# Layer norms as factors on the projections' outputs, and fewer tokens behind the second attention, in a two-layer decoder trunk

**Profiler page.** One profiled execution on the slowest core, in us unless ns is written; L12 is line 12 of the kernel. 1 busy time (PEld: TensorE's weight loads), 2 busy tenths in 40 slices (PEclk: granted clock), 3 DMA queues, 4 the chain that ended last, 5 costly groups with the idle time before them and its releaser, 6 DMA issues.

```text
span 1806.8 us, 40662 instructions
## 1 busy us (share of the span) xinstructions
PE 1645.3 (91%) x16938; PEld 1555.7 (86%) x16938; DVE 835.1 (46%) x1268; ACT 837.5 (46%) x1281; POOL 145.9 (8%) x279
## 2 busy tenths in 40 slices
PE   5899479999988999999998999888888899999998
PEld 4899369899778999999998899855668899999998
DVE  3564764443254555555223321366632555555222
ACT  4223513333433677666113577255533567676111
POOL 0021759120000000000000000000000000000000
PEclk8999779999989999999999999989889999999999
DMA  4222000000012223223332122400012133333322
GB/s 109 75 77 64 3 13 4 4 4 4 28 47 70 70 82 93 87 87 100 91 96 64 47 81 82 143 1 0 0 36 82 53 87 93 86 88 106 97 83 76
DMA packets 210862, 113.45 MB, mean 63 GB/s; under 512 B 8032, under 2 KB 207410, under 8 KB 210770
## 3 DMA queue, kind: packets, MB, share of 16 engines
q1 hardware_dynamic: 210162, 109.93, 21.1%
q10 hardware_dynamic: 608, 2.16, 0.3%
HBM read 109.95 MB, written 2.13 MB: 62 GB/s over the span
## 4 chain that ended last, share of the span: by engine, by line
PE 81%; DVE 9%; ACT 5%; issue 3%; DMA 1%; ACTq 0%; DVEq 0%; SPq 0%
PE BK L628 80%; DVE ALL L1589 1%; DVE SS L1589 1%; PE BK L1086 1%; ACT XB L1159 1%; ACT L1159 1%; DVE XNL L1582 1%; ACT PR L1159 1%; DVE PR L1586 1%; DVE QZ L1589 1%; DVE MX L2080 1%; DMA XIN<-in_x_dram 1%; DVE WLO L1582 0%; PE BK L719 0%; DVE ALL L1585 0%
## 5 line engine op out<-in xcount | busy, mean ns | idle before, releaser
L628 PE MATMUL BK<-XNH,WHI 128*128 128x264 f32 x2400 | 504.9, 292 | 51.2 <-DVE XNL L1582 25.2
L628 PE MATMUL BK<-XNH,WLO 128*128 128x264 f32 x2400 | 494.4, 288 | 0.0
L628 PE MATMUL BK<-XNL,WHI 128*128 128x264 f32 x2400 | 494.0, 287 | 0.0
L628 PEld LDWEIGHTS BK<-XNH,WHI 128*128 128x128 f32 x2400 | 381.7, 192 | 59.6 <-issue 41.9
L628 PEld LDWEIGHTS BK<-XNL,WHI 128*128 128x128 f32 x2400 | 378.0, 191 | 0.0
L628 PEld LDWEIGHTS BK<-XNH,WLO 128*128 128x128 f32 x2400 | 377.5, 191 | 0.0
L1582 DVE TENSOR_TENSOR WLO<-RAW,WHI 128x1024 fp32r<-128x1024 f32 (+1 forms) x182 | 236.0, 1298 | 270.1 <-ACT WHI L1159 270.0
L1159 ACT ACTIVATE WHI<-RAW 128x1024 fp32r<-128x1024 f32 (+1 forms) x182 | 202.1, 1112 | 127.4 <-PE BK L628 126.9
L1589 DVE SCALAR_TENSOR_TENSOR CA<-CP,PRM,CA 128x528 f32<-128x528 f32 x176 | 135.3, 769 | 125.4 <-ACT CA L1159 113.5
L1159 ACT ACT_TABLE_LOAD x122 | 156.5, 1283 | 6.4 <-issue 3.6
L628 PE MATMUL BK<-GH,WHI 128*128 128x264 f32 x704 | 143.8, 285 | 0.0
(11 more groups left out here) (259 smaller groups left out, 2031.3 us busy)
## 6 DMA issues: line engine op xcount, KB each, us to landing
RAW<-in_ffn_w_up_dram SPq DMA_DIRECT2D x88, 512.0 KB, 3.9
RAW<-in_ffn_w_down_dram SPq DMA_DIRECT2D x32, 704.0 KB, 4.7
RAW<-in_odd_w_in_dram SPq DMA_DIRECT2D x24, 512.0 KB, 3.8
RAW<-in_even_w_in_dram SPq DMA_DIRECT2D x22, 512.0 KB, 3.9
CB<-cum_dram SPq DMA_DIRECT2D x8, 528.0 KB, 9.0
RAW<-in_even_w_out_dram SPq DMA_DIRECT2D x8, 512.0 KB, 4.2
RAW<-in_odd_w_out_dram SPq DMA_DIRECT2D x8, 512.0 KB, 4.3
XIN<-in_x_dram ACTq DMA_DIRECT2D x4, 512.0 KB, 8.2
```

Of the source, the lines that this page charges most:

```text
L628: return pe.matmul(o, l, r, start=start, stop=stop, skip_group_check=check)
```

**Timings so far.**

- runs: 1808.1, 1808.27, 1812.61 us; median 1808.27
- profiled execution: 1808.54 us, span 1806.8 us
- mean granted TensorE clock: 0.957 of full speed
- TensorE busy: 1645.3 us (91%)
- VectorE, ScalarE busy: 835.1 us (46%), 837.5 us (46%)
- DMA: 113.45 MB, mean 63 GB/s

**Reference program.**

```python
for layer in range(DEPTH):
    hn = rms_norm(h, mix_norm[layer])
    if layer % 2 == 0:
        p = hn @ even_w_in[i]                    # 1024 -> 2816
        mix = concatenate([rwkv7_mix(p[..., :2560], ...), s5_mix(p[..., 2560:], ...)]) @ even_w_out[i]
    else:
        p = hn @ odd_w_in[i]                     # q, k, v and 16 forget columns
        mix = fox_mix(p, ...) @ odd_w_out[i]
    h = h + mix
    x = rms_norm(h, ffn_norm[layer])
    u = depthwise_causal_conv_3(x @ ffn_w_up[layer]) + ffn_conv_b[layer]     # 1024 -> 5632
    gate, val = split(u, 2)
    h = h + (silu(gate) * val) @ ffn_w_down[layer]                            # 2816 -> 1024
return h[:, 16:]

rms_norm(x, gain) = x * rsqrt(mean(x * x, axis=-1) + 1e-6) * gain
```

**Change tried.** The norm's token factor no longer goes into the GEMM's input. The input is H x gain, split into high and low part (x_high on ScalarE, x_low on VectorE) right behind each residual tile; the factor multiplies the GEMM's output while it is taken out of PSUM (scaled, VectorE), for in0, up0, in1, the forget columns and up1. The input's two buffers alternate between GEMMs (XN, YN) so that the next input can be written while the present one is read. For up0, in1 and up1 first_pair is replaced by first_units: unit 0, then unit 1, with the last norm sum behind unit 0's third input tile. The up loops are ordered anew on ScalarE and VectorE. Behind the second attention out1 and up1 compute tokens 12 to 527 in two pieces of 258, and down1 tokens 16 to 527 in one piece of 512. At the start the 16 small loads that the norm needs go ahead of the weights, each block of X has its own semaphore, and the first two weight splits stand ahead of the transposes.

```diff
+        tokens = {"out1": (12, 258, 2), "up1": (12, 258, 2), "down1": (N_META, SEQ, 1)}
+        def pieces(g):
+            t0, w, n = tokens.get(g, (0, HT, 2))
+            return [slice(t0 + w * h, t0 + w * h + w) for h in range(n)]
...
-        x_in = {g: (XNH, XNL) for g in ("in0", "out0", "in1", "out1", "up0", "up1")}
+        x_in = {g: (XNH, XNL) for g in ("in0", "out0", "up1")}
+        x_in.update({g: (YNH, YNL) for g in ("up0", "in1", "out1")})
...
-            for s in range(2):
-                load(order[0], 0, s)
...
+            assert n == N_PRM_ROWS
+            for s in range(2):
+                load(order[0], 0, s)
...
+            def products_of(g, s, k, k0, slot, start, stop):
+                xh, xl = x_in[g]
+                for n, (w, x) in enumerate(((WHI, xh), (WHI, xl), (WLO, xh))):
+                    for h, t in enumerate(pieces(g)):
+                        last = mm(BK[:, 2 * slot + h, 0:t.stop - t.start], w[:, s, k, :], x[:, k0 + k, t],
+                                  start and n == 0, stop and n == 2)
+                return last
...
+            def first_units(g):
+                u0, q0, _, _ = at[g]
+                for s in range(2):
+                    pe.wait_ge(S("w_lo"), u0 + s + 1)
+                    pe.wait_ge(S("ps_free"), q0 + s - 1)
+                    for k in range(KD):
+                        if s == 0:
+                            pe.wait_ge(S("x_lo"), x_ready[g] - KD + k + 1)
+                        last = products_of(g, s, k, 0, s, k == 0, k == KD - 1)
+                        if s == 0 and k == 2:
+                            norm_sum(norm_of[g], KD - 1, 1)
+                    last.then_inc(S("w_used"), 1)
             def first_pair(g):
...
                 for k in range(KD):
                     pe.wait_ge(S("x_lo"), x_ready[g] - KD + k + 1)
+                    if k == KD - 2:
+                        for j in range(KD):
+                            norm_sum(norm_of[g], j, j % 2)
...
-                pe.wait_ge(S("x_in"), 80)
+                pe.wait_ge(S(f"x_in{j}"), 16)
...
+            def x_high(g, k, h_done):
+                if some(h_done):
+                    act.wait_ge(S("ps_free"), h_done)
+                own_wait()
+                t = slice(pieces(g)[0].start, T)
+                fn(x_in[g][0][:, ds(k, 1), t], H[:, ds(k, 1), t], ACT.Copy, scale=PRM[:, ds(GAIN[g] + k, 1)])\
+                    .then_inc(S("x_hi"), 1)
...
+                def body(i):
+                    if some(i):
+                        split(g, i, 1)
+                        conv(i - 1, 1)
+                        high_part(i - 1)
+                    if isinstance(i, int) and i == KF - 1:
+                        split(after[g], 0, 0)
+                    else:
+                        split(g, i + 1, 0)
+                    conv(i, 0)
+                    gate(i)
+                rounds(act, KF, body, first=True)
+                conv(KF - 1, 1)
+                high_part(KF - 1)
...
+            def x_low(g, k):
+                n = norm_of[g]
+                xh, xl = x_in[g]
+                t = slice(pieces(g)[0].start, T)
+                ve.wait_ge(S("x_hi"), KD * n + k + 1)
+                stt(xl[:, ds(k, 1), t], H[:, ds(k, 1), t], PRM[:, ds(GAIN[g] + k, 1)], f32(xh[:, ds(k, 1), t]),
+                    ALU.mult, ALU.subtract).then_inc(S("x_lo"), 1)
+            def scaled(g, o, q, slot):
+                ve.wait_ge(S("w_used"), at[g][0] + q + 1)
+                if not some(q):
+                    ve.wait_ge(S("rms"), 2 * norm_of[g] + 2)
+                tt(kept(g, o), banks(g, 2 * slot), kept(g, RSTS[g][:, :, :]), ALU.mult).then_inc(S("ps_free"), 1)
...
+                def body(i):
+                    if some(i):
+                        split(g, i, 1)
+                        taps(i - 1, 1)
+                        gated(i - 1)
+                    taken(i, 0)
+                    if isinstance(i, int) and i == KF - 1:
+                        split(after[g], 0, 0)
+                    else:
+                        split(g, i + 1, 0)
+                    if some(i):
+                        low_part(i - 1)
+                    taps(i, 0)
+                    taken(i, 1)
+                rounds(ve, KF, body, first=True)
...
+                for u in range(S5_TILES):
+                    scaled("in0", UIN[:, u:u + 1, :], 20 + u, u)
...
-                ts(halves(CUM[0:16, 0, :]), BK[0:16, 4:6, 0:HT], BF[0:16, 0:1], None, ALU.add).then_inc(S("f_rd"), 1)
+                step(tt(halves(CUM[0:16, 0, :]), BK[0:16, 4:6, 0:HT], halves(RST1[0:16, 0, :]), ALU.mult))
+                ts(CUM[0:16, 0, :], CUM[0:16, 0, :], BF[0:16, 0:1], None, ALU.add).then_inc(S("f_rd"), 1)
```

More of the change, by code:

```diff
@@ L147, in decoder_trunk @@
         PRAW = z("PRAW", 6, P)
[L148 to L158, removed]
+        SQ0 = put("SQ0", [P, 2, T], F32, (END - 8 * T) // 32 * 32)
+        z = row(ypos - 4 * 3 * T)
+        SQ1 = z("SQ1", 2, T)
+        RST1 = z("RST1", 1, T)
+        MLP = []
+        for l, start in enumerate((hpos, zpos)):
+            z = row(start)
+            MLP.append([z(f"GH{l}", KF, T, dt=F32R), z(f"GL{l}", KF, T, dt=F32R), z(f"CP{l}", 2, T + 2),
+                        z(f"CA{l}", 2, T), z(f"SG{l}", T), z(f"GT{l}", T)])
+            assert z.pos[0] <= (ypos - 12 * T, END - 4 * T - 32)[l]
+        RST0 = put("RST0", [P, 1, T], F32, zpos + 109568)
+        SQS = {"in0": SQ0, "up0": SQ1, "in1": SQ1, "up1": SQ1}
+        RSTS = {"in0": RST0, "up0": RST1, "in1": RST1, "up1": RST0}
+        GAIN = {"in0": PC_MIX, "up0": PC_FFN, "in1": PC_MIX + KD, "up1": PC_FFN + KD}
         z = row(zpos)
@@ L226, in decoder_trunk @@
         GLS = z("GLS", 2, T)
-        z = row(zpos)
+        fox0 = hpos
+        z = row(fox0)
         QKV = z("QKV", 24, T)
@@ L305, in decoder_trunk @@
         }
-        x_in = {g: (XNH, XNL) for g in ("in0", "out0", "in1", "out1", "up0", "up1")}
-        x_in["down0"] = x_in["down1"] = (GH, GL)
+        x_in = {g: (XNH, XNL) for g in ("in0", "out0", "up1")}
+        x_in.update({g: (YNH, YNL) for g in ("up0", "in1", "out1")})
+        x_in.update({f"down{l}": (MLP[l][0], MLP[l][1]) for l in range(2)})
         x_ready, n_x = {}, 0
@@ L1277, in _ @@
             act.wait_ge(S("consts"), 2)
+            act.wait_ge(S("prm_cp"), 1)
             if "mix0" in stages:
[L1279 to L1286 removed]
+                for k in range(KD):
+                    x_high("in0", k, 0)
+                for k in range(KD):
+                    square("in0", k, k % 2)
+                inverse_norms("in0")
                 def body(i):
@@ L1444, in _ @@
                 split("out0", 0, 0)
-                gemm("out0", squares("out0"))
+                gemm("out0", residual("out0"))
             if "ffn0" in stages:
-                norm("up0")
+                split("up0", 0, 1)
+                inverse_norms("up0")
                 up(0)
@@ L1561, in _ @@
                 split("out1", 0, 0)
-                gemm("out1", squares("out1"))
+                gemm("out1", residual("out1"))
             if "ffn1" in stages:
-                norm("up1")
+                split("up1", 0, 1)
+                inverse_norms("up1")
                 up(1)
@@ L1671, in up, with taken @@
                 mc = uc // 2
+                GH, GL, CP, CA, SG, GT = MLP[l]
                 x0 = x_ready[f"down{l}"] - KF
-                ve.wait_ge(S("x_lo"), x_ready[g])
+                t = slice(pieces(f"down{l}")[0].start, T)
+                split(g, 0, 1)
                 ve.memset(CP[:, :, 0:2], 0.0).then_inc(S("cp0"), 1)
                 ve.wait_ge(S("cp0"), l + 1 if "ffn0" in stages else 1)
-                def use(i, s):
+                def taken(i, s):
+                    if some(uc + 2 * i + s - 1):
+                        ve.wait_ge(S("conv"), uc + 2 * i + s - 1)
+                    scaled(g, CP[:, s:s + 1, 2:T + 2], 2 * i + s, s)
@@ L1701, in _ @@
+                rounds(ve, KF, body, first=True)
+                taps(KF - 1, 1)
+                gated(KF - 1)
+                low_part(KF - 1)
+            if "mix0" in stages:
+                for u in range(2):
+                    split("in0", 0, u)
             for j in range(5):
@@ L1721, in _ @@
                 ve.memset(PB[:, :, 0:1], 0.0).then_inc(S("pb0"), 1)
-                norm("in0", PC_MIX)
+                for k in range(KD):
+                    x_low("in0", k)
                 ve.wait_ge(S("pb0"), 1)
@@ L1726, in use @@
                     u = 2 * i + s
+                    if some(u - 1):
+                        ve.wait_ge(S("shift"), u - 1)
+                    scaled("in0", PB[:, s:s + 1, 1:T + 1], u, s)
                     ve.wait_ge(S("ps_free"), u + 1)
@@ L2015, in _ @@
             if "ffn0" in stages:
-                norm("up0", PC_FFN)
                 up(0)
@@ L2130, in _ @@
             if "ffn1" in stages:
-                norm("up1", PC_FFN + KD)
                 up(1)
```

255 lines of the change are left out of this document (115 added, 140 removed).

**Outcome.** Faster: a run takes 3.0% less time than it did.

The changed kernel took 1755.55 us, the median of four runs from 1753.62 to 1756.5, against 1808.26 for the kernel before beside it: a ratio of 0.9704, 95% interval 0.9691 to 0.9716. Forecast were 1753, with a range of 1743 to 1782. The profiled execution is 1756.28 us, its span 1754.5. TensorE is busy 92% of it, VectorE 51%, ScalarE 38%.

A forecast was written before the change was run, and what follows sets the result against it. TensorE was taken to bound the long projections, with gains at hand-overs or in the matmuls. 12.9 + 12.6 + 8.6 + 5 - 0.5 + 1.0 + 5.3 + 10.5 = 55.4; 1808.5 - 55.4 = 1753 us, range 1743 to 1782.

The forecast's parts named there:

- Hand-overs: Into up0, up1 and in1: TensorE's gaps close, gaining 12.9, 12.6 and 8.6 us.
- Start: Start and in0: matmuls begin at about 24.5, unit 2 at 48.5; gain taken as 5 us, range -1 to 8.
- 4 us later: Start: one bound on its timing, the other being 2 us sooner; weights stand behind 16 small loads, 5 us.
- Columns: Behind the second attention: fewer columns save 1.0 us in out1, 5.3 in up1 and 10.5 in down1.
- lower end of 4.0: down1: gain of 4.0 us if all 123.2 ns of a matmul scale with the columns.
- 13 ns come on top: TensorE matmul of 264 columns: 110 ns for the columns at 2.4 GHz and 13 ns fixed, kept for 512.
- half-rate row: Two matmuls just after a gap: 220 ns each, 264 columns at 1.2 GHz; taken to show a fixed part exists.
- Ring: Up loops: VectorE and ScalarE waiting in turn take 11.2 us per two units, under TensorE's 11.8 and 11.6.
- Rival 1: Up loops: the ring sets the pace, 12.5 us per turn with the loads, total 1776; chance 0.17.
- rival 3: Up loops: ring so long the kernel is slower than before, from 13.3 us per turn; 1840 at 14; chance 0.04.
- Rival 4: Hand-overs stay partly exposed or in0's start loses: half of 34 + 5 lost, 1773; chance 0.07.
- Attention and in1's rest: Attention, and in1 from the forget gate on: forecast gain 0 in both stretches.

The follow-up runs named there:

- the late sum: Changed kernel with the last norm sum behind unit 1 instead of inside unit 0 in up0, in1 and up1: 1778.3 us, ratio 0.9835.
- without kept tokens: Changed kernel with out1, up1 and down1 streaming two pieces of 264 columns again, down1 on all 528 tokens: 1766.8 us, ratio 0.9759.
- two doses: Changed kernel with table loads back in both up loops, 1765.0 us; changed kernel with up0's product of SiLU and gate formed three times on VectorE, 1758.1 us.
- the lock-step run: Changed kernel with units 0 and 1 of up0, in1 and up1 in lock-step again, last norm sum ahead of tile 7: 1790.7 us, ratio 0.9882.

**Why the prediction was right.**

**Hand-overs** (12.9 + 12.6 + 8.6 = 34.1): right in mechanism, and short by some 2: they gave some 36, and the up loops, of which the forecast expected nothing, 3.5 more. The forecast priced units 0 and 1 at 123.2 ns each and set against that the old gap in the chain; its stretches ended where the stream was back, at 598.62 and 1418.08, and there the old kernel still went at 220 ns per matmul for 3.4 and 3.2 us, like the rows right behind the earlier gap. That is worth 2.9, more than the miss. What hides the last residual's copy and subtraction, 42 matmuls of unit 0, did hide them; and Ln and Exp did fit behind the rest of the pair, as the late sum shows, which uncovers them. The forget gate's wait, forecast at 1.4 us, is 1.3.

**Start** (5): the failed term. I followed it to unit 2 and took what is gained there as gained at the end. Unit 2 came at 50.34, 3.7 us sooner than before and not 5.5. The first matmul on X came at 25.68 and not 24.5, since VectorE's first copy of X stood behind the weight splits, for which SP's sixteen loads ahead of the weights had made it wait; and from there to the end of the pair's sums it was 21.0 us and not 19.6, part of it at half rate. The bound "4 us later" held this, the value taken didn't. What then was lost, the half-rate stretch behind unit 2's wait and the slower matmuls in the mixing, lies past the place where my sum stopped.

**Columns** (16.8): right in direction, mis-sized: 11.5 by the loops. Two prices failed, both in down1, which gave 5.8 us instead of 10.5, near the lower end of 4.0. One is the 123.2 ns for 264 columns, a mean over up1 and down1: in down1 they take 121.1, in the kernel before as without kept tokens, so 2.2 us of the gain were never there. The other is the step from "13 ns come on top" to the same 13 for 512 columns: 512 are 213.3 at 2.4 GHz and take 231.2, so 17.8 come on top, and 2.5 us go. The half-rate row, from which I argued for a fixed part, shows none at all at 1.2 GHz and so could not size it at 2.4. The Trainium skill's figure ("TensorE: Matmul & The Clock Gate", "Back-to-back issue gap"), taken for 512 columns alone, gave 215.8 ns; the trace has 231.2.

**Ring** (11.2 us per turn): right that it doesn't set the pace and that both table loads go, none being left in the loop. Measured by two doses it is 10.5 to 10.7, so my sum of rows was 0.5 to 0.7 too high. Rival 1's condition was made true with the loads brought back: it costs 9 us and not 23, as the loop shows 12.0 per turn and not 12.5. For rival 3 a turn of 13.3 would have been needed. The estimate of 13.9 from the Trainium skill ("ScalarE: Activation LUTs", "What ACT_TABLE_LOAD costs") falls with it: one load in the ring adds its own 1.28 us and no second figure beside it.

**Rival 4** (hand-overs half exposed) was the right place to doubt: the lock-step run gives such a kernel, with nine tenths of them exposed. The half was priced at 20 us; this costs 32.

**Attention and in1's rest** (0): they moved by 3.7 and -1.7 without being touched. In1's 968 matmuls took 124.1 us before, 125.8 here, and in the other traces of the same code 125.8 or 124.3. Here the granted clock is 0.57 from 1009 to 1013 us, behind the wait at 1008.38, and in the kernel before 1.00 in the 4 us behind the like wait (1032.85 to 1036.85), so this too is the clock; a term of such a size can't be read from one pair of traces. The total came within 3 us of the forecast with some luck: what the start and the columns fell short was made up by the hand-overs, by the loops and by the attention's 3.7.

The range's own ends do not follow from the terms: the columns' upper ends and the start's take 6.9 + 0.6 + 3 = 10.5 off 1753, so 1742.5 and not 1744. Nothing else rests on that.

**What to carry to other kernels.**

To close a hand-over, ask of its first unit what it cannot start without: here the split of the inputs brought little by itself, and most of the gain came when unit 0 waited for one weight only and held the norm's sum early. Follow a gain to the end of the span and not to the next milestone; here a sooner unit 2 was given back to half-rate matmuls behind it. And before a difference of a few us is explained, in an unedited stage above all, compare that stage over several runs of the same code.

**What was not expected of the hardware.**

- At a granted clock of 1.00 the time of a matmul beyond its columns at 2.4 GHz was 12.6 ns for 258 columns, 12.4 for 264 in the up loops, 11.1 for 264 in down1 and 17.8 for 512; at half rate 264 columns took 220 ns, nothing beyond 1.2 GHz.
- With the same instructions the attention took 153.2 to 159.7 us: a pair took 19.5, 20.5 or 22.2 us, by whether and where matmuls at half rate fell into it. Twelve more matmuls per pair, 1.4 us put into a wait of about that length, held the granted clock at 1.00 and made it 145.
- Bringing back 82 table loads, 105 us of ScalarE, cost 9 us: the load ahead of SiLU ran inside ScalarE's wait for VectorE.
